# Convolution block: ScalarE multiplies the fourth modulation's weights by the condition, GpSimd only loads and sums them

**Profile.** One profiled execution on the slowest core, in us unless ns is written; L12 is line 12 of the kernel. 1 busy time (PEld: TensorE's weight loads), 2 busy tenths in 40 slices (PEclk: granted clock), 3 DMA queues, 4 the chain that ended last, 5 costly groups with the idle time before them and its releaser, 6 DMA issues. The chain is left out here.

```text
span 2781.4 us, 47292 instructions
## 1 busy us (share of the span) xinstructions
PE 2607.8 (94%) x17706; PEld 2382.8 (86%) x17706; DVE 2173.7 (78%) x2487; ACT 1481.3 (53%) x1930; POOL 936.9 (34%) x586
## 2 busy tenths in 40 slices
PE   7999889999997998978998977999999999999997
PEld 7998689999996998758998846999999999999986
DVE  5677666766787675986855895898989898989888
ACT  4336443343434334514334514777777777777765
POOL 6980069879789992125900030000000000000000
PEclk9998899999998998999999987999999999999998
DMA  8763267667655654324554413999989999999985
GB/s 300 256 233 129 100 215 253 230 227 256 215 214 212 220 187 140 129 79 171 183 190 147 160 49 153 355 341 335 353 330 354 337 348 341 345 345 344 345 309 215
DMA packets 129208, 670.57 MB, mean 241 GB/s; under 512 B 14672, under 2 KB 14992, under 8 KB 80064
## 3 DMA queue, kind: packets, MB, share of 16 engines
q1 hardware_dynamic: 111024, 604.72, 59.3%
q0 software_dynamic: 18064, 64.21, 6.7%
HBM read 667.82 MB, written 1.05 MB: 240 GB/s over the span
## 5 line engine op out<-in xcount | busy, mean ns | idle before, releaser
L1695 PE MATMUL work<-xT_hi,wh_gu 128*128 128x256 f32 x2088 | 600.1, 287 | 33.1 <-DVE xT_lo L948 12.4
L1696 PE MATMUL work<-xT_lo,wh_gu 128*128 128x256 f32 x2088 | 598.0, 286 | 0.0
L1697 PE MATMUL work<-xT_hi,wl_gu 128*128 128x256 f32 x2088 | 597.1, 286 | 0.0
L1695 PE MATMUL work<-wh_gu,mixT_hi 128*128 128x256 f32 x1792 | 509.3, 284 | 4.3 <-DVE mixT_lo L1408 3.0
L1696 PE MATMUL work<-wl_gu,mixT_hi 128*128 128x256 f32 x1792 | 507.5, 283 | 0.0
L1697 PE MATMUL work<-wh_gu,mixT_lo 128*128 128x256 f32 x1792 | 507.1, 283 | 0.0
L851 DVE TENSOR_TENSOR wl_gu<-raw_gu,wh_gu 128x2048 fp32r<-128x2048 f32 x158 | 389.7, 2466 | 92.3 <-ACT wh_gu L394 91.8
L1695 PEld LDWEIGHTS work<-xT_hi,wh_gu 128*128 128x128 f32 x2088 | 407.6, 195 | 42.8 <-issue 29.6
L1696 PEld LDWEIGHTS work<-xT_lo,wh_gu 128*128 128x128 f32 x2088 | 407.9, 195 | 4.8
L1697 PEld LDWEIGHTS work<-xT_hi,wl_gu 128*128 128x128 f32 x2088 | 407.5, 195 | 0.0
L856 DVE TENSOR_TENSOR wl_d<-raw_d,wh_d 128x1024 fp32r<-128x1024 f32 x157 | 242.2, 1543 | 179.7 <-ACT wh_d L401 179.7
(11 more groups left out here) (431 smaller groups left out, 4798.6 us busy)
## 6 DMA issues: line engine op xcount, KB each, us to landing
raw_gu<-in_w_gu SPq DMA_DIRECT2D x271, 1024.0 KB, 5.3
raw_d<-in_w_d SPq DMA_DIRECT2D x269, 512.0 KB, 5.3
scratch<-in_w_gu SPq DMA_DIRECT2D x112, 1024.0 KB, 7.3
scratch<-in_w_d SPq DMA_DIRECT2D x112, 512.0 KB, 7.9
scratch<-in_w_mod POOLq DMA_DIRECT2D x96, 512.0 KB, 3.6
scratch<-in_s_b POOLq DMA_DIRECT2D x16, 256.0 KB, 2.9
rows<-in_norm_post POOLq DMA_DIRECT2D x6, 512.0 KB, 4.5
rows<-in_ln_g POOLq DMA_DIRECT2D x4, 512.0 KB, 5.6
```

The costliest lines, as they stand in the source:

```text
L1695: pe.matmul(out_, w[0], m[0], start=start, stop=False)
L1696: pe.matmul(out_, w[0], m[1], start=False, stop=False)
L1697: return pe.matmul(out_, w[1], m[0], start=False, stop=stop)
```

**Timings so far.**

| quantity | before |
|---|---|
| median of 3 executions | 2783.05 us |
| the profiled execution, and its span | 2783.34 us, 2781.4 us |
| busy: TensorE / VectorE / ScalarE / GpSimd | 2607.8 / 2173.7 / 1481.3 / 936.9 us |
| GpSimd multiply (L1626), page mean | 3418 ns |
| GpSimd add (L1627), page mean, first three modulations | 3458 ns |
| ScalarE copy of 128 x 1024 (L401), page mean | 1058 ns |
| load of a modulation block, issue to landing, median | 3.6 us |

**Computes.**

```python
# first block, layer 1, the convolution sublayer
p = h @ c_w_in[o]
gate_b = p[..., :SC_WIDTH]
gate_c = p[..., SC_WIDTH:2 * SC_WIDTH]
xt = p[..., 2 * SC_WIDTH:]
mix = (gate_b * causal_depthwise_conv(gate_c * xt, c_conv_w[o])) @ c_w_out[o]
x = x + rms_norm(mix, norm_post[l, 1])
...
# second block, for each of two layers; c is one row of 1024 numbers
c_act = jax.nn.silu(c)
mod = c_act @ mod_w[layer] + mod_b[layer]      # mod_w[layer]: 1024 x 6144
```

**Change tried.** The fourth modulation (block 4) gets its own code. ScalarE multiplies each loaded block by its column of `c_act`, three blocks in each of the eight convolution units, at fixed places in its order. The first of every eight goes directly into the sum, the others stay in their buffer. GpSimd issues the loads and adds 21 of the 24 blocks. A buffer is loaded again when its addition (or, for the first of eight, ScalarE's multiplication) is done. The other three modulations stay as they were.

```diff
             def cmix(b):
                 U = START[b]
+                def scaled(m):
+                    dst = MACC[3][m // 8] if m % 8 == 0 else MW[m % 3]
+                    act.wait_ge(mod_in[m % 3], 16 * (8 * 3 + m // 3 + 1))
+                    act.activation(dst, MW[m % 3], ACT.Copy, scale=c_act[:, m % 8:m % 8 + 1]).then_inc(mod_scaled, 1)
+
                 for n in range(8):
                     hi(U + n + 1)
+                    scaled(3 * n)
                     act.wait_ge(d_used, U + n + 1)
                     act.activation(CXT[n % 2], c_bank(n, 2), ACT.Copy).then_inc(c_x, 1)
+                    scaled(3 * n + 1)
                     act.wait_ge(c_y, n + 1)
                     mix_hi(MH[:, n, :], CY[n % 2])
+                    scaled(3 * n + 2)
...
+            def last_modulation():
+                pool.wait_ge(xt_l, 4 * (MOD_AT[3] + 1))
+
+                def load(n):
+                    m = n - 3
+                    if m >= 0 and m % 8 == 0:
+                        pool.wait_ge(mod_scaled, m + 1)
+                    elif m >= 0:
+                        pool.wait_ge(mod_term, 72 + m - m // 8)
+                    pool.dma_start(MW[n % 3], A["w_mod"][72 + n]).then_inc(mod_in[n % 3], 16)
+
+                for n in range(3):
+                    load(n)
+                for n in range(24):
+                    acc = MACC[3][n // 8]
+                    if n % 8:
+                        pool.wait_ge(mod_scaled, n + 1)
+                        if n % 8 > 1:
+                            pool.wait_ge(mod_term, 72 + n - 1 - (n - 1) // 8)
+                        TT(acc, acc, MW[n % 3], ALU.add).then_inc(mod_term, 1)
+                    if n + 3 < 24:
+                        load(n + 3)
+                pool.wait_ge(mod_term, 72 + 21)
+                pool.memset(small[:, 7:8], 0.0).then_inc(mod_sums, 1)
...
-                    if b in MOD_AT:
+                    if b in MOD_AT[0:3]:
                         modulation(MOD_AT.index(b))
+                    if b == MOD_AT[3]:
+                        last_modulation()
```

More of the change, by code:

```diff
@@ L236, in program @@
         mod_in = [sem(f"mod_in{i}") for i in range(3)]
+        mod_scaled = sem("mod_scaled")
         mod_term, mod_sums, mod_cols, mod_copied = (sem("mod_" + n) for n in ("term", "sums", "cols", "copied"))
```

**Effect.** The kernel now needs 0.71% more time.

| | before | after |
|---|---|---|
| median | 2784.44 us | 2802.87 us |
| the profiled execution's span | 2781.4 us | 2801.3 us |
| busy: TensorE / VectorE / ScalarE / GpSimd | 2607.8 / 2173.7 / 1481.3 / 936.9 us | 2613.8 / 2168.9 / 1505.7 / 837.8 us |
| convolution stage, first L851 (now L861) to the end of the last L1074 (now L1084) | 82.1 us | 105.1 us |
| from there to the end of the residual (L1008, now L1018) | 31.3 us | 29.1 us |

The kernel became slower: the ratio after to before is 1.0071, with a 95% interval of 1.0056 to 1.0085. GpSimd lost 99 us of busy time and ScalarE gained 24, yet the stage in which this happens grew by 23 us. The stage ran from 769.87 to 851.96 us before, and from 769.43 to 874.52 us now.

A forecast was written before the change was run, and what follows sets the result against it. The prediction took VectorE and GpSimd together to set the convolution stage's pace. Its terms, 28 - 6 - 8 = 14 us slower, gave 2797 us, between 2774 and 2818.

The forecast's parts named there:

- the additions exclude VectorE's own work: Convolution stage: GpSimd's 2.6 additions per unit, 6.3 us, exclude VectorE's own work of about 6.4 us.
- ScalarE has room for three copies: Convolution units: ScalarE can fit three copies of about 1.06 us each.
- The waits for loads that the forecast gave ScalarE: Convolution stage: ScalarE, waiting in order for loads, passes every delay to the next unit's weights and so to TensorE.
- 12.7 us a unit: Convolution stage: 6.3 us of additions plus about 6.4 us of VectorE's own work, 4 us above the 8.76 us before.
- the 28: Convolution stage: 4 us more per unit over seven periods, 28 us slower.
- two or three additions fall into the wait for the first unit and give back 6 us: Head of the convolution stage: two or three additions fall into the wait for the first unit, taking back 6 us.
- 8 us are given back behind the stage: After the convolution stage GpSimd is silent; some four delays of VectorE at 2 us each go, 8 us on the path.
- GpSimd's table comes earlier and that nothing waits for it: Block 6: its table starts earlier, but nothing waited for it; no time was credited.

**Why the prediction was right in direction, and which terms were off.**

The forecast was 2797 us, 14 us slower, and the measured median is 2802.87, 18.4 us above the median of before. The main cause is the one forecast: two or three additions on GpSimd in each convolution unit, where there was one, hold up VectorE, which sets the pace there. With the additions shrunk to 16 of 1024 columns and all else left, the kernel took 2772.48 us, against 2781.87 us of the kernel before beside it, and the stage of the eight convolution units shrank from 105.1 to 75.1 us.

What the forecast did not see is why the old hold-ups had been cheap. Sum what each VectorE instruction of the stage took beyond its undisturbed length: 22.5 us before, 30.4 us now, only 8 us more. VectorE's waits for the copy that ScalarE makes of the next unit's weights grew from 2.3 to 16.9 us. Together that is nearly all of the 23.0 us by which the stage grew. Before, over half of the hold-ups (12.2 us) fell on the last small VectorE instruction of a unit (L1074), and ScalarE made that copy meanwhile; and TensorE, busy all of the 40 us from 800 to 840, needed about as long for a unit as VectorE. With the additions and ScalarE's multiplications both shrunk to 16 columns the stage took 72.6 us, so the old GpSimd work cost it 9.5 us (82.1 us before) for its 22.5 us of hold-ups. Now the hold-ups fall on the preparation of the weights and on the start of the convolution, where nothing that VectorE needs next runs beneath them, and cost nearly their full length.

- The step "the additions exclude VectorE's own work" was right as a mechanism and mis-sized. The forecast took the whole 6.3 us of additions per unit. In a full unit of the changed kernel VectorE was held up 4.4 us: the two subtractions that make the weights' low parts (L861 and L866) 0.50 and 2.19, and the first scaling of the convolution (L1175) 1.69 us. With only every third addition whole, the one that falls mostly into VectorE's wait, the stage was 79.9 us, so that third cost 4.8 of 30.0 us. An overlap, not a duration, is the price.
- The Trainium skill (SBUF — State Buffer, section "Who interferes with whom") says that a VectorE instruction with two SBUF inputs contends with a GpSimd instruction that reads SBUF, that one with at most one SBUF input and outside the two-port modes does not, and that the one issued first keeps the ports for its whole length. The trace agrees on the first two: L866 (two SBUF inputs) took 3.40 instead of 1.21 us, and the product that opens the convolution (L1174, one input in PSUM) took 0.41 us under an addition, no longer than without one. On the third it does not agree throughout: before, a multiplication of GpSimd begun at 815.92 us took 5.05 us, where others took 2.85, while VectorE's L856, begun at 817.13 us, took its usual 1.21. The same page of the Trainium skill says that `tensor_scalar` can enter such a two-port mode; the trace agrees, as L1175 took 2.04 instead of 0.35 us.
- The step "ScalarE has room for three copies" failed as it was used: ScalarE has time, but not at every place. The forecast charged nothing, and VectorE now waits 2.42 us per unit for the next weights' high part. About 1 us of this is the multiplication that stands in front of it. The rest is ScalarE's copy of 1.9 us, which before ran while VectorE's small L1074 was held up, and so did not show. With the multiplications shrunk to 16 columns and the additions whole the wait was 1.58 us, and the stage 4.9 us shorter in the profile. The waits for loads that the forecast gave ScalarE did not show: in a full unit it waited 6.79 us for VectorE and for no load.
- These two errors nearly cancel, and that is luck: 12.7 us a unit were forecast, and a full unit took 13.34. Over the seven distances from the second unit's first VectorE instruction on, the mean went from 9.40 us (786.10 to 851.88) to 13.02 (785.78 to 876.93), 3.6 us more where the sum said 4, and so 25.4 us for the 28. The unit that the sum took as typical, 8.76 us, was one of five short ones; the other two had already lost over 2 us to additions that met the weights.
- The step "two or three additions fall into the wait for the first unit and give back 6 us" failed. ScalarE's second multiplication stands behind the copy of the first unit's result, and the first addition began at 779.21 us, when VectorE's wait had ended at 778.12. Nothing came back. The stage, forecast at 22 us more, grew by 23.0; it ends before the last wait for weights, 2.4 us of the 25.4.
- The step "8 us are given back behind the stage" was mis-sized: 2.2 us came back. One of its two examples, a subtraction held up by 2.2 us at 842.89 us, lies inside the stage, where the additions go on. The projection is bound by TensorE (busy 23.00 of 23.00 us from 875 to 898), and took 23.4 us where it had taken 23.7, though VectorE's delays in it are gone. Only in the residual did a silent GpSimd shorten the path, from 7.6 to 5.7 us. That GpSimd's table comes earlier and that nothing waits for it was right: the lag of about 20 us at the end of the residual is still 20.3 us at block 6.

Timeline of VectorE in the kernel after, in that residual; the second row took 3.18 us before, while GpSimd was adding:

```profile
897.90 2.51 DVE L1014 TENSOR_TENSOR scratch<-acc,rows 128x1024 f32<-128x1024 f32 x2 [1.43 <-PE acc L1735]
...
902.29 1.28 DVE L1018 SCALAR_TENSOR_TENSOR residual<-scratch,small,residual 128x1024 f32<-128x1024 f32 x1
```

What stays open: how much of the 23 us the multiplications by themselves explain. The profiles say 2.5 to 4.9 us; the medians do not settle it. Nor do the runs show what decides whether GpSimd's instruction or VectorE's second subtraction goes first.

**What to carry to other kernels.**

Moving half of a GpSimd job to another engine can raise the rate of the half that stays. Where GpSimd's two-input instructions meet a stage that VectorE paces, count the microseconds in which each overlaps VectorE's SBUF work, and ask whether they are now packed more densely than before. Then ask of each hold-up what runs beneath it: one under which the next work gets ready can be nearly free, and the same length elsewhere is paid in full. An in-order engine has room only at those places of its order behind which nobody waits; a copy of 1 us in front of the next weights is on the path though the engine is half idle.

**What the runs showed of the hardware.**

- A held-up instruction can hide another engine's work. Before, VectorE's L1074 was held about 2 us per unit, and ScalarE's 1.9 us weight copy ran under it. With the additions and the multiplications shrunk to 16 columns that copy shows as a wait of 1.57 us; the unit, then bound by TensorE, took 8.64 us where it had taken 8.76.
- TensorE left without weights for some 4.5 us came back at wider spacing: after the idle time that ended at 802.06 us the matmuls of 256 columns followed each other at about 0.21 us until 804.75 (granted clock 0.50, the level of 1.2 GHz), and at 0.12 us from 805.04 on (1.00, the level of 2.4 GHz). In the full units of this stage that did not set the pace, as ScalarE's L640 did not wait for TensorE there.
